# Feed-forward norms of a two-layer diffusion step: which engine rounds the even row chunks

## The edit

In the feed-forward norms 2, 3 and 5 ScalarE no longer makes the rounded copies of chunks 0, 2, 4 and 6. VectorE makes each of them as a `tensor_copy`, two chunks after it scaled the chunk and right in front of the subtraction that takes the rest. Both engines now count up `h_hi`, so each waits for the other's copy of the chunk before. Norm 0 is left as it was. 24 copies of 128x320 change engines (three norms, two halves, four chunks).

```diff
                             ins.then_inc(h_val, 1)
-                            act.wait_ge(h_val, 16 * NORM_BEFORE.index(nn) + 8 * h + k + 1)
-                            act.activation(half_of(h2[:, k, 0, :], h), h_value(h, k), ACT.Copy).then_inc(h_hi, 1)
+                            if not nn or k % 2:
+                                act.wait_ge(h_val, 16 * NORM_BEFORE.index(nn) + 8 * h + k + 1)
+                                act.wait_ge(h_hi, chunk(nn, h, k) - 1)
+                                act.activation(half_of(h2[:, k, 0, :], h), h_value(h, k), ACT.Copy).then_inc(h_hi, 1)
                             after_chunk(nn, h, k, ready)
                             continue
...
                     if k >= 2 and k % 2 == 0:
+                        if nn and nn in NORM_BEFORE:
+                            dve.wait_ge(h_val, 16 * NORM_BEFORE.index(nn) + 8 * h + k - 1)
+                            dve.wait_ge(h_hi, chunk(nn, h, k - 2) - 1)
+                            dve.tensor_copy(half_of(h2[:, k - 2, 0, :], h), h_value(h, k - 2)).then_inc(h_hi, 1)
                         dve.wait_ge(h_hi, chunk(nn, h, k - 2))
```

## The program it belongs to

```python
def _rms_norm(x, g):
    y = xf * lax.rsqrt(jnp.mean(xf * xf, axis=-1, keepdims=True) + EPS)
    return (y * g.astype(jnp.float32)).astype(x.dtype)

def _modulate(x, mod, s, g):
    h = _rms_norm(x, g)
    return h * (1 + mod[:, :, 3 * s + 1]) + mod[:, :, 3 * s]

def _swiglu(h, w13, w2):
    a, b = jnp.split(h @ w13, 2, axis=-1)
    return (jax.nn.silu(a) * b) @ w2

def _ffn_sublayer(x, mod, s, g, w13, w2):
    return x + 0.5 * mod[:, :, 3 * s + 2] * _swiglu(_modulate(x, mod, s, g), w13, w2)
```

## Where the time went without the edit

| what | value |
|---|---|
| time, median of 3 runs | 2891.29 us (2891.26 to 2892.46) |
| time of the profiled execution | 2891.28 us |
| span of the profiled execution | 2889.5 us |
| TensorE busy (matmul) | 2849.0 us, 99% |
| VectorE busy | 2110.9 us, 73% |
| ScalarE busy | 1185.1 us, 41% |
| GpSimd busy | 337.0 us, 12% |
| mean granted TensorE clock | 0.996 |

### Its profile

How to read it: one execution, slowest core, us unless ns; L and a number is a source line. 1 busy time by engine, 2 the same in 40 slices (tenths; PEclk the granted TensorE clock), 3 DMA queues, 4 the chain that set the end, 5 groups by cost and what they waited for, 6 DMA issues and landing times. The chain is left out here.

```text
span 2889.5 us, 46652 instructions
## 1 busy us (share of the span) xinstructions
PE 2849.0 (99%) x18130; PEld 2656.8 (92%) x18130; DVE 2110.9 (73%) x4045; ACT 1185.1 (41%) x2192; POOL 337.0 (12%) x424
## 2 busy tenths in 40 slices
PE   8999999999999999999999999999999999999998
PEld 5999999978789999999999998798887978999998
DVE  5898987766668989778878775755747467866856
ACT  5433535354666334356334353313222134533433
POOL 1000003120030000021000021202111023000001
PEclk9999999999999999999999999999999999999999
DMA  6544343521014433424332323323223231422221
GB/s 258 151 146 133 114 134 111 176 70 54 16 52 132 144 124 100 134 74 124 123 110 91 106 81 108 110 87 124 68 89 108 81 131 37 103 79 88 72 90 66
DMA packets 94237, 303.52 MB, mean 105 GB/s; under 512 B 10752, under 2 KB 21280, under 8 KB 93120
## 3 DMA queue, kind: packets, MB, share of 16 engines
q1 hardware_dynamic: 67328, 223.03, 23.6%
q0 software_dynamic: 21296, 63.58, 7.9%
q10 hardware_dynamic: 5392, 13.92, 1.3%
HBM read 285.14 MB, written 7.49 MB: 101 GB/s over the span
## 5 line engine op out<-in xcount | busy, mean ns | idle before, releaser
L2539 PE MATMUL ps<-g,w 128*128 128x320 f32 x4224 | 625.1, 310 | 1.3 <-DVE x L1655 1.3
L2539 PEld LDWEIGHTS ps<-g,w 128*128 128x128 f32 x4224 | 620.6, 188 | 2.3 <-issue 1.5
L2506 PE MATMUL ps<-h,w 128*128 128x320 f32 x3744 | 579.2, 310 | 4.1 <-DVE swu L1806 3.7
L2506 PEld LDWEIGHTS ps<-h,w 128*128 128x128 f32 x3744 | 556.1, 188 | 6.6 <-DVE swu L1806 5.3
L2506 PE MATMUL ps<-e,w 128*128 128x320 f32 x2808 | 437.3, 310 | 0.7 <-DVE w L1705 0.7
L2506 PEld LDWEIGHTS ps<-e,w 128*128 128x128 f32 x2808 | 418.2, 188 | 0.9 <-issue 0.9
L1526 DVE TENSOR_TENSOR w<-raw,w 128x1024 fp32r<-128x1024 f32 (+1 forms) x243 | 280.8, 1159 | 158.1 <-ACT w L906 141.3
L2687 PE MATMUL ps<-w,h 128*128 128x512 f32 x1596 | 367.5, 391 | 0.1
L2687 PEld LDWEIGHTS ps<-w,h 128*128 128x128 f32 x1596 | 298.3, 188 | 62.6 <-ACT rg L1470 1.0
L919 ACT ACTIVATE w<-w2s 128x512 fp32r<-128x512 f32 x312 | 193.5, 630 | 265.0 <-DVE w2s L1678 83.1
L906 ACT ACTIVATE w<-raw 128x1024 fp32r<-128x1024 f32 x123 | 128.9, 1061 | 259.0 <-PE ps L2373 131.2
(11 more groups left out here) (295 smaller groups left out, 3633.9 us busy)
## 6 DMA issues: line engine op xcount, KB each, us to landing
raw<-in_ws SPq DMA_DIRECT2D x303, 512.0 KB, 3.8
cond<-in_ada POOLq DMA_DIRECT2D x80, 512.0 KB, 3.9
raw<-in_ws SPq DMA_DIRECT2D x96, 384.0 KB, 3.1
raw<-in_ada SPq DMA_DIRECT2D x32, 512.0 KB, 3.6
cond_em<-in_ada POOLq DMA_DIRECT2D x16, 512.0 KB, 3.8
e<-tsum POOLq DMA_DIRECT2D x12, 640.0 KB, 6.3
ada<-in_ada SPq DMA_DIRECT2D x5, 1024.0 KB, 17.8
rst<-in_state ACTq DMA_DIRECT2D x4, 1024.0 KB, 4.8
```

What stands on the lines that cost most here:

```text
L2506: mm = pe.matmul(ps[:, 4 * s + bank, 0:HT], w2[:, at // 2, wi, c:c + P], rhs(k, ri), start=start and k + wi + ri == 0, stop=(k == 3 and wi ...
L2539: mm = pe.matmul(pair_half(pr, half), w2[:, slot_of(n), wi, c:c + P], half_of(g2[:, k, ri, :], half), start=k + wi + ri == 0, stop=(k == n ...
```

## Measured

New time over old: 1.0019, so close to no change.

The changed kernel takes 2896.97 us, median of 20 runs, against 2891.29 us, median of 20 runs of the kernel before: 5.7 us more, ratio 1.0019 with a 95% interval of 1.0013 to 1.0025. By the bound of 0.2% that is no clear difference; by its interval it is slower.

A forecast was written before the change was run, and what follows sets the result against it. The prediction took TensorE to bound the kernel: a second half starting some 0.9 us late and ending 0.4 to 0.9 us later still makes 1.3 to 2 us a norm, about 5 us in three, 2896.4 us, range 2892.5 to 2900.0.

The forecast's parts named there:

- ScalarE's relief can save no more than 0.7 us a norm: Inside a norm TensorE waits little, so the change can save under 0.7 us a norm, about 2 us in three.
- A copy costs VectorE 0.45 us: Each of VectorE's four added copies a half was estimated at 0.45 us, 1.8 us a half.
- The handover term: Passing between engines costs about 0.11 us, once into and once out of a VectorE copy at most.
- The first half delays the start of the second by 0.9 us: Copies fill VectorE to 9.9 of 10.10 us in a norm's first half; the second starts some 0.9 us late.
- VectorE's waits for the second variance: In the filled first half, VectorE's fixed waits for the second variance no longer fit, so the second half starts late.
- The second half ends 0.4 to 0.9 us later still: Last ScalarE copy of the second half ends 8.8 to 9.2 us after the first scale, 0.4 to 0.9 us more.
- the last ScalarE copy must follow VectorE's copy of chunk 6: In the second half it waits for VectorE's old work and 1.8 us of copies, then takes 0.58 us on ScalarE.
- TensorE follows it at once: TensorE follows each copy at once, so it ends the norm 1.3 to 2 us later.
- Nothing gives time back: Nothing behind the three changed norms has slack to give back their cost of about 5 us.
- The forecast of 1.3 to 2 us a norm: TensorE ends each changed norm 1.3 to 2 us later; three norms cost about 5 us.
- the last chunk as the one that ends the norm: The last ScalarE copy of the second half, 0.4 to 0.9 us later, sets when TensorE ends the norm.

## Review

### Why the prediction was right, and where its reasons were not

The forecast was about 5 us more, 2896.4 us; the change cost 5.7 us, 2896.97 against 2891.29 us, ratio 1.0019 (1.0013 to 1.0025).

The main cause is VectorE's program order in the three changed norms: its four extra copies in each half push back what TensorE and ScalarE wait for there, and the copy of chunk 2 of the second half stands behind the weight split between chunks 3 and 4, where TensorE waits 1.58 us for it. TensorE, which had nearly no slack in a norm, stands idle for the difference: a norm takes 21.98 us instead of 20.13, three make 5.6 us. With the split moved behind the norm in the changed kernel the second half took 10.77 us against 10.71 before and 11.84 changed, a norm took 20.9 us, and the kernel 2894.64 us. With each copy one chunk earlier on VectorE, in front of the split, a norm took 21.0 us and the kernel 2894.16 us.

A norm's length runs here from the product that spreads the scale factors of its first half to the first product of the next weight blocks; the product that spreads those of the second half cuts it into a first part and a second, called the second half here. Of a chunk, the rest is what the rounded copy leaves.

One share stays open. In each norm GpSimd's work drew out three of VectorE's instructions that lead to TensorE's waits: the copies of chunks 0 and 2 in the first half, by 0.19 and 0.30 us, and the split in the second, by 0.49 us. No run took GpSimd's work away, so how much of the 1.86 us a norm would go with it is not shown.

Point by point:

- *TensorE bounds the kernel, so ScalarE's relief can save no more than 0.7 us a norm.* Its bound held, and the relief was small. ScalarE became 10 us less busy over the span, and TensorE's waits for its copies in the three changed norms went from 1.2 us to none; in their place came 9.5 us of waits for VectorE's copies.
- *A copy costs VectorE 0.45 us: 0.32 for the copy and the rest for handovers.* The copies took 0.31 to 0.32 us where nothing disturbed them, as estimated from copies of 512 and 128 columns. The handover term failed: VectorE sat idle for 0.2 us in all in front of the 24 copies. (The 0.11 us that it was sized by were none, as TensorE was still busy with the products before; where it did wait, its product began 0.05 to 0.15 us after the copy's end.) But half of the copies ran beside GpSimd and took 0.35 to 0.66 us, for which the prediction had no term. That makes 0.42 us a copy on average, so the size was near by luck.
- *The first half delays the start of the second by 0.9 us.* The size was near: the first part of a norm became 0.74 us longer. The reason named, VectorE's waits for the second variance, was a later link only. TensorE first waits 0.69 us for the copy of chunk 0 and 0.89 us for that of chunk 2, and its sums of squares, which the variance needs, stand behind the products of chunk 2 in its own order. With the copies added to VectorE but ScalarE's still the ones that TensorE reads, the first part lost only 0.19 us; with VectorE's copies one chunk earlier, 0.28 us. So most of it is the place of the copies that count, behind the scales of the next two chunks. For chunk 0 the place alone decided nothing: its copy ended 0.18 us after the same sum of GpSimd in both places, and the gain was at chunk 2.
- *The second half ends 0.4 to 0.9 us later still, as the last ScalarE copy must follow VectorE's copy of chunk 6.* This step failed in its place and was short in size: the second half lost 1.12 us, and the last chunk was not what set it. The last ScalarE copy itself came as forecast, 8.98 us after the first scale of the half (8.36 before, 8.8 to 9.2 forecast). What failed is that TensorE follows it at once: the copy ended at 2462.51 and its products began at 2463.08, as TensorE had waited 1.58 us at chunk 2 and was still behind. The prediction added up VectorE's work over the whole half and looked at the last chunk, where it should have looked at the copy with the longest stretch of VectorE's work in front of it. The VectorE lines of the changed kernel show that stretch (L1602 is a scale, L1528 the split, L1608 a copy, L1611 a rest):

```profile
2455.67 0.54 DVE L1602 SCALAR_TENSOR_TENSOR tmp_u<-x,amul,ps 128x320 f32<-128x320 f32 x1
2456.12 1.71 DVE L1528 TENSOR_TENSOR w<-raw,w 128x1024 fp32r<-128x1024 f32 x1
2457.76 0.53 DVE L1602 SCALAR_TENSOR_TENSOR tmp_u<-x,amul,ps 128x320 f32<-128x320 f32 x1
2458.22 0.31 DVE L1608 CAST h<-e2s 128x320 fp32r<-128x320 f32 x1
2458.56 0.49 DVE L1611 TENSOR_TENSOR h<-e2s,h 128x320 fp32r<-128x320 f32 x1
```

  Between the rest of chunk 0 (ended 2455.75) and the copy of chunk 2 stand a scale, the split and another scale, 2.5 us. Behind it VectorE keeps up: the next copies start 1.67 and 1.41 us apart, and TensorE needs 1.76 us for two chunks. That the copies' place alone does not explain the second half was shown by the kernel in which ScalarE's copies still counted and VectorE made the same copies besides: it lost 1.19 us there, as ScalarE then waited 0.85 us for a chunk that VectorE scaled late, behind the split, a copy and a rest. Of that stretch 0.80 us were delay beside GpSimd. So what VectorE's program holds there is the cause, copies, split and the delay beside GpSimd together, and not which engine's copy is read.
- *Nothing gives time back.* Nearly so: between the first and the second changed norm the delay fell by 0.35 us.

The forecast of 1.3 to 2 us a norm thus met the measured 1.86 us with three wrong terms in it: the handovers, where GpSimd's delays took their place, the reason for the late second half, and the last chunk as the one that ends the norm. That they added up to 5 us is in part luck.

### What to carry to other kernels

Before moving work to an engine that is less busy on average, follow that engine's program in the stretch itself and find the longest run of instructions that would stand in front of the moved one: here the largest wait was there, and not at the end of the stretch. A copy that another engine waits for should stand in front of bulk work such as a weight split, and bulk work that nobody waits for belongs behind the stretch, if nothing there contends with it (moved in the kernel before, without the copies, the same split cost 0.48 us a norm). Relief for an engine is worth what the bounding engine waits for it, here at most 0.7 us a norm, TensorE's whole idle time in it.

### What the runs showed of the hardware

A copy of VectorE that began while GpSimd was at a 128x320 instruction was stretched, and ended a fixed time after it. In the changed kernel's timeline, a GpSimd sum and a copy, then a GpSimd rest and a copy, then a small GpSimd instruction of 80x4 elements and a copy, then the GpSimd rest beside the split:

```profile
2447.03 0.86 POOL L724 TENSOR_TENSOR tmp_q<-tmp_q 128x320 f32<-128x320 f32 x1
2447.46 0.62 DVE L1608 CAST h<-e2s 128x320 fp32r<-128x320 f32 x1
...
2460.88 0.88 POOL L762 TENSOR_TENSOR h<-e2s,h 128x320 fp32r<-128x320 f32 x1 [0.82 <-ACT h L983]
2461.30 0.65 DVE L1608 CAST h<-e2s 128x320 fp32r<-128x320 f32 x1
...
2450.05 1.02 POOL L728 TENSOR_TENSOR nrs<-nvar,mhalf 80x4 f32<-80x4 f32 x1 [0.46 <-DVE nvar L1575]
2450.47 0.32 DVE L1608 CAST h<-tscr 128x320 fp32r<-128x320 f32 x1
...
2455.87 0.89 POOL L762 TENSOR_TENSOR h<-e2s,h 128x320 fp32r<-128x320 f32 x1 [1.52 <-ACT h L983]
```

The first two copies ended 0.18 us after GpSimd, and so did all twelve stretched ones of this trace, whatever their start. The twelve others took 0.31 to 0.32 us: among them the one shown inside the 1.02 us of the 80x4 instruction, and the one that began 0.16 us ahead of a GpSimd rest (at 2452.22). The split in the second half shows the same: it took 1.71 us, when a GpSimd rest had begun 0.25 us ahead of it. Before the change the split began 0.14 us ahead of the rest; it took 1.22 us, and the rest 1.82 us instead of 0.88. The 0.49 us are part of the wait of 1.58 us. In the kernel before with the split moved behind the norm, GpSimd's last rest, begun while a split ran, took 1.35 us instead of 0.88.

The Trainium skill, "SBUF — State Buffer", section "Who interferes with whom", states that VectorE and GpSimd share a pair of ports to SBUF as an exclusive lock: a VectorE copy in a two-port mode, or a VectorE instruction with two inputs in SBUF against a GpSimd instruction that reads SBUF, blocks GpSimd's instruction or is blocked by it for the whole instruction, by which was issued first. The trace agrees for the 128x320 instructions, with copies that end 0.18 us after GpSimd whatever their start, and with the later of the two as the one that is drawn out. It differs for the 80x4 instruction of GpSimd, as far as the profile's times of it go: the copy beside it began 0.42 us after its start, took 0.32 us and ended 0.28 us before its end.
